# Reordering the pooling branch and the first output projection of a hybrid conv/pool decoder layer

## The edit

`diff` gets an address of its own (it shared one with `ln_sq_t`). VectorE computes branch a's product directly after branch a's convolution, then the difference of pool chunk 0, then the mean of squares of the layer norm, the difference of pool chunk 1, and only then the layer norm's reciprocal and product. GpSimd takes the window sums ahead of the copy of `pc` into `steps`. TensorE turns branches a and b, then multiplies the two pool chunks (each as soon as its difference is there), starts `out0` with branch a's three chunks, turns branch pool and the fifth modulation group, and ends `out0` with the pool chunks and branch b chunk by chunk. ScalarE copies the first four turned blocks ahead of branch b's Silu. The pool jobs move ahead of the two `new_p` jobs in the list of PSUM banks, so that `out0` stands in the bank that `new_b_prompt` had.

```diff
     s("ln_var", "dve")
-    for k in ("new_a_prompt", "new_a_sample", "new_b_prompt", "new_b_sample", "new_p_prompt", "new_p_sample"):
+    for k in ("new_a_prompt", "new_a_sample", "new_b_prompt", "new_b_sample"):
+        b(k, "act")
+    for m in range(CC):
+        b(f"pool{m}", "dve")
+    for k in ("new_p_prompt", "new_p_sample"):
         b(k, "act")
     s("mod4", "dve")
-    for m in range(CC):
-        b(f"pool{m}", "dve")
...
-        diff = at(77.125, "diff", [P, CC, T])
+        diff = at(200, "diff", [P, CC, T])
...
         # GpSimd
-            for buf, written, first, chunks, start, hist in ((ua, ...), (ub, ...), (pc, (act_read, J.read(f"pc{CC - 1}")), ...)):
-                pool.wait_ge(*written)
-                nc.gpsimd.tensor_copy(steps[...], buf[...]).then_inc(steps_ready, 1)
+            pool.wait_ge(ua_done, 2 * CA)
+            take_steps(ua, 0, CA, WA, SA)
+            pool.wait_ge(dve_read, J.read(f"ab{CB - 1}"))
+            take_steps(ub, CA, CB, WB, SB)
...
             # (the window sums of pc0 and pc1 follow)
+            take_steps(pc, CA + CB, CC, WP, SP)
             pool.wait_ge(act_read, J.read("new_p_sample"))
...
         # ScalarE
             copy_rows(4, "mod3")
+            for i in range(4):
+                copy_new(i)
             act.wait_ge(lnn, 1)
             act.wait_ge(ua_done, 2 * CA)
             for m in range(CB):
                 nc.scalar.activation(cat[:, CA + m, :], vb[:, m, :], ACT.Silu, ...).then_inc(cat_b, 1)
-            for i, (name, rows_n, cols) in enumerate((... six blocks ...)):
-                nc.scalar.activation(new_rows[0:rows_n, i, 0:cols], ready(name)[0:rows_n, 0:cols],
-                                     ACT.Copy).then_inc(act_read, 1)
+            copy_new(4)
+            copy_new(5)
...
         # VectorE
             (branch a's convolutions)
-            mean_square(ready("ln_var"), DB, dve_read)
-            dve.wait_ge(ln_rt, 1)
-            chain(nc.vector.reciprocal(rstd[:, :], rstd[:, :]))
-            nc.vector.tensor_tensor(vb[:, :, :], vb[:, :, :], by_token(rstd[:, :], CB), ALU.mult).then_inc(lnn, 1)
             dve.wait_ge(act_read, J.read(f"ba{CA - 1}"))
             nc.vector.tensor_tensor(cat[:, 0:CA, :], va[:, :, :], ba[:, :, :], ALU.mult).then_inc(cat_a, 1)
-            for m in range(CC):
+            def difference(m):
                 dve.wait_ge(win_done, m + 1)
                 (four instructions on diff[:, m], the last counts diff_ready)
-            take_mod(4)
+            difference(0)
+            mean_square(ready("ln_var"), DB, dve_read)
+            difference(1)
+            dve.wait_ge(ln_rt, 1)
+            chain(nc.vector.reciprocal(rstd[:, :], rstd[:, :]))
+            nc.vector.tensor_tensor(vb[:, :, :], vb[:, :, :], by_token(rstd[:, :], CB), ALU.mult).then_inc(lnn, 1)
             for m in range(CC):
                 nc.vector.tensor_scalar(cat[:, CA + CB + m, :], ready(f"pool{m}")[:, 0:T], vecs[:, m, 37:38], None,
                                         ALU.mult).then_inc(dve_read, 1)
+            take_mod(4)
...
         # TensorE
-            pe.wait_ge(steps_ready, 3)
+            pe.wait_ge(steps_ready, 2)
             new_rows_of("a", ua, CA, 0, WA, SA)
             new_rows_of("b", ub, CB, CA, WB, SB)
+            pe.wait_ge(pw_in, 64)
+            for m in range(CC):
+                pe.wait_ge(diff_ready, m + 1)
+                sum_product(f"pool{m}", [(pw[:, m, :], diff[:, m, :])])
+            # out_part(c, ks): the matmuls of out{c} over the chunks ks; first opens the bank, last counts it full
+            pe.wait_ge(wout_in, 16)
+            pe.wait_ge(cat_a, 1)
+            out_part(0, branch_a, first=True)
+            pe.wait_ge(steps_ready, 3)
             new_rows_of("p", pc, CC, CA + CB, WP, SP)
             mod_of(4)
-            pe.wait_ge(pw_in, 64)
-            pe.wait_ge(diff_ready, CC)
-            for m in range(CC):
-                sum_product(f"pool{m}", [(pw[:, m, :], diff[:, m, :])])
-            pe.wait_ge(wout_in, 16)
-            pe.wait_ge(cat_a, 1)
-            pe.wait_ge(cat_b, CB)
             pe.wait_ge(dve_read, J.read(f"pool{CC - 1}"))
-            for c in range(C):
-                sum_product(f"out{c}", [(w_out_sb[:, k, c * P:(c + 1) * P], cat[:, k, :]) for k in range(C)])
+            out_part(0, branch_p)
+            for i, k in enumerate(branch_b):
+                pe.wait_ge(cat_b, i + 1)
+                out_part(0, (k,), last=k == branch_b[-1])
+            for c in range(1, C):
+                out_part(c, range(C), first=True, last=True)
```

More of the change, by code:

```diff
@@ L635, in _, with take_steps @@
             pool.wait_ge(pads, 7)
-            for buf, written, first, chunks, start, hist in (
-                    (ua, (ua_done, 2 * CA), 0, CA, WA, SA), (ub, (dve_read, J.read(f"ab{CB - 1}")), CA, CB, WB, SB),
-                    (pc, (act_read, J.read(f"pc{CC - 1}")), CA + CB, CC, WP, SP)):
-                pool.wait_ge(*written)
+            def take_steps(buf, first, chunks, start, hist):
                 nc.gpsimd.tensor_copy(steps[:, first:first + chunks, :].rearrange("p m (b l) -> p m b l", b=NSEQ),
@@ L778, in _, with copy_new @@
             copy_rows(4, "mod3")
+            def copy_new(i):
+                name, rows_n, cols = (("new_a_prompt", SA, DA), ("new_a_sample", NS, DA), ("new_b_prompt", SB, DB),
+                                      ("new_b_sample", NS, DB), ("new_p_prompt", SP, DC), ("new_p_sample", NS, DC))[i]
+                nc.scalar.activation(new_rows[0:rows_n, i, 0:cols], ready(name)[0:rows_n, 0:cols],
+                                     ACT.Copy).then_inc(act_read, 1)
+            for i in range(4):
+                copy_new(i)
             act.wait_ge(lnn, 1)
@@ L783, in _ @@
                                      scale=vecs[:, m, 35:36]).then_inc(cat_b, 1)
-            for i, (name, rows_n, cols) in enumerate((("new_a_prompt", SA, DA), ("new_a_sample", NS, DA),
-                                                      ("new_b_prompt", SB, DB), ("new_b_sample", NS, DB),
-                                                      ("new_p_prompt", SP, DC), ("new_p_sample", NS, DC))):
-                nc.scalar.activation(new_rows[0:rows_n, i, 0:cols], ready(name)[0:rows_n, 0:cols],
-                                     ACT.Copy).then_inc(act_read, 1)
+            copy_new(4)
+            copy_new(5)
             rsqrt_root(act, 1)
@@ L1608, in new_rows_of, with out_part @@
                     done(ins)
-            pe.wait_ge(steps_ready, 3)
+            pe.wait_ge(steps_ready, 2)
             new_rows_of("a", ua, CA, 0, WA, SA)
             new_rows_of("b", ub, CB, CA, WB, SB)
+            pe.wait_ge(pw_in, 64)
+            for m in range(CC):
+                pe.wait_ge(diff_ready, m + 1)
+                sum_product(f"pool{m}", [(pw[:, m, :], diff[:, m, :])])
+            def out_part(c, ks, first=False, last=False):
+                ps = start(f"out{c}") if first else tile(f"out{c}")
+                for k in ks:
+                    ins = nc.tensor.matmul(ps[:, 0:T], w_out_sb[:, k, c * P:(c + 1) * P], cat[:, k, :],
+                                           start=(k == 0), stop=(last and k == ks[-1]))
+                if last:
+                    done(ins)
+            pe.wait_ge(wout_in, 16)
+            pe.wait_ge(cat_a, 1)
+            branch_a, branch_b, branch_p = range(CA), range(CA, CA + CB), range(CA + CB, C)
+            out_part(0, branch_a, first=True)
+            pe.wait_ge(steps_ready, 3)
             new_rows_of("p", pc, CC, CA + CB, WP, SP)
             mod_of(4)
-            pe.wait_ge(pw_in, 64)
-            pe.wait_ge(diff_ready, CC)
-            for m in range(CC):
-                sum_product(f"pool{m}", [(pw[:, m, :], diff[:, m, :])])
-            pe.wait_ge(wout_in, 16)
-            pe.wait_ge(cat_a, 1)
-            pe.wait_ge(cat_b, CB)
-            pe.wait_ge(dve_read, J.read(f"pool{CC - 1}"))
-            for c in range(C):
-                sum_product(f"out{c}", [(w_out_sb[:, k, c * P:(c + 1) * P], cat[:, k, :]) for k in range(C)])
+            pe.wait_ge(dve_read, J.read(f"pool{CC - 1}"))
+            out_part(0, branch_p)
[4 more added lines that the diff above has]
+                out_part(c, range(C), first=True, last=True)
             ps = start("rms2")
```

## What the kernel has to compute

```python
def decoder_layer(x, c, ...):                      # 256 prompt tokens + 8 x 4 sample tokens = 288
    sh_m, sc_m, g_m, sh_f, sc_f, g_f = split(silu(c) @ w_ada + b_ada, 6)
    h = rms_norm(x, norm_mix_g) * (1 + sc_m) + sh_m
    xa, ca, ba, a_b, g_b, p_c = split(h @ w_in)    # 3*384, 2*384, 256 columns
    ya, na = ba * causal_conv(ca * xa, 3 taps)                          # branch a, 384 wide
    yb, nb = silu(layer_norm(causal_conv(a_b * sigmoid(g_b), 31 taps))) # branch b, 384 wide
    # branch pool, 256 wide: mean over the last 2, 4, 8 or 16 tokens minus the token itself,
    # then a 64 x 64 product in each of 4 groups and a scale
    yc, nc = (einsum(window_mean(p_c) - p_c, pool_w)) * pool_scale
    x = x + g_m * (concatenate([ya, yb, yc]) @ w_out)                   # 1024 x 1024
    h = rms_norm(x, norm_ffn_g) * (1 + sc_f) + sh_f
    x = x + g_f * moe_ffn(h, ...)                  # 64 experts, top 8, one shared expert
    return x, na, nb, nc                           # na, nb, nc: the last input rows of each branch
# depth 1, then a final rms_norm
```

## Baseline

| what | value |
|---|---|
| median of 3 runs | 748.89 us (747.68 to 750.21) |
| the profiled execution's own time | 746.27 us |
| its span in the trace | 744.5 us |
| busy: PE, DVE, ACT, POOL | 639.0 (86%), 294.2 (40%), 147.7 (20%), 73.1 (10%) us |
| mean granted TensorE clock | 0.936 of full speed |
| memory read | 262.68 MB, mean 358 GB/s over the span |
| chain of waits that ended last, by engine | PE 59%, DMA 26%, SP queue 7%, ACT 3%, DVE 2% |

### Profiler output for the unedited kernel

The page is one execution under the profiler, slowest core; times in us unless marked ns, Lnnn a source line. Parts: engine busy times, 40 slices in busy tenths (PEclk is TensorE's granted clock), DMA queues, the critical chain, the costliest instruction groups (busy, mean ns, idle before and its releaser), DMA issues.

```text
span 744.5 us, 11092 instructions
## 1 busy us (share of the span) xinstructions
PE 639.0 (86%) x3962; PEld 357.1 (48%) x3962; DVE 294.2 (40%) x876; ACT 147.7 (20%) x253; POOL 73.1 (10%) x109
## 2 busy tenths in 40 slices
PE   3589998697999999997989999999797689299392
PEld 3357775475974444553534554454333244046141
DVE  2429946234441244353433344344323033123145
ACT  3131113103512212121111122121202011012023
POOL 4000311901010010000100001001000001000000
PEclk9899999699799999999999999999989799699697
DMA  8999653943976999999999999999999999965932
GB/s 274 407 410 398 245 226 124 393 187 146 377 289 234 421 420 419 418 421 409 414 418 420 420 405 416 420 412 422 418 420 418 420 420 421 419 287 212 421 134 64
DMA packets 48107, 260.89 MB, mean 350 GB/s; under 512 B 6629, under 2 KB 10369, under 8 KB 23203
## 3 DMA queue, kind: packets, MB, share of 16 engines
q1 hardware_dynamic: 41750, 248.74, 82.5%
q0 software_dynamic: 5616, 10.42, 3.8%
q10 hardware_dynamic: 685, 1.01, 0.6%
HBM read 262.68 MB, written 4.16 MB: 358 GB/s over the span
## 4 chain that ended last, share of the span: by engine, by line
PE 59%; DMA 26%; SPq 7%; ACT 3%; DVE 2%; issue 2%; POOL 1%; DVEq 0%; ACTq 0%
PE gu_ps L1765 21%; DMA gu_w<-in_w_up 21%; PE y_ps L1797 8%; DMA w_in_sb<-in_w_in 5%; PE y_ps L1570 3%; PE gu_ps L1570 3%; PE bank L1698 3%; PE bank L1570 3%; SPq L530 2%; PE bank L1699 2%; PE gu_ps L1687 2%; PE bank L1512 2%; PE gu_ps L1512 2%; SPq L531 2%; PE y_ps L1512 2%
## 5 line engine op out<-in xcount | busy, mean ns | idle before, releaser
L1765 PE MATMUL gu_ps<-gu_w,xg 128*32 128x512 f32 (+2 forms) x1248 | 215.2, 629 | 41.0 <-DMA gu_w<-in_w_up 40.5
L1765 PEld LDWEIGHTS gu_ps<-gu_w,xg 128*32 128x32 f32 (+2 forms) x1248 | 71.1, 128 | 182.4 <-issue 182.4
L1797 PE MATMUL y_ps<-d_w,hidT 128*32 128x512 f32 (+2 forms) x624 | 105.8, 596 | 0.5 <-ACT hidT L829 0.5
L1202 DVE TENSOR_TENSOR hidg<-silg,gu_ps 128x256 f32<-128x256 f32 x30 | 18.5, 617 | 196.4 <-ACT silg L827 195.3
L1698 PE MATMUL bank<-scat,y_lo 128*128 128x288 f32 x232 | 75.1, 342 | 2.4 <-DVE acc L1363 2.3
L696 POOL DMA_INDIRECT x_rows<-h_rows,slot_i x30 | 32.1, 1070 | 443.6 <-DVE slot_v L1269 439.6
L1363 DVE TENSOR_TENSOR acc<-bank,acc 128x288 f32<-128x288 f32 x120 | 54.5, 457 | 46.6 <-PE bank L1699 42.8
L1699 PE MATMUL bank<-scat,y_hi 128*128 128x288 f32 x232 | 65.5, 297 | 0.0
L1284 DVE SCALAR_TENSOR_TENSOR y_lo<-y_ps,slot_v,y_hi 128x1024 fp32r<-128x1024 f32 x29 | 37.2, 1284 | 52.7 <-ACT y_hi L837 52.7
L837 ACT ACTIVATE y_hi<-y_ps,slot_v 128x1024 fp32r<-128x1024 f32 x29 | 32.3, 1114 | 123.8 <-PE y_ps L1797 123.8
L1797 PEld LDWEIGHTS y_ps<-d_w,hidT 128*32 128x32 f32 (+2 forms) x624 | 31.5, 122 | 50.1 <-issue 49.1
(11 more groups left out here) (368 smaller groups left out, 611.0 us busy)
## 6 DMA issues: line engine op xcount, KB each, us to landing
gu_w<-in_w_gate SPq DMA_DIRECT2D x64, 1024.0 KB, 15.5
gu_w<-in_w_up SPq DMA_DIRECT2D x64, 1024.0 KB, 20.1
d_w<-in_w_down SPq DMA_DIRECT2D x64, 1024.0 KB, 21.8
ada<-in_w_ada SPq DMA_DIRECT2D x6, 4096.0 KB, 20.7
w_in_sb<-in_w_in SPq DMA_DIRECT2D x1, 4608.0 KB, 30.4
w_out_sb<-in_w_out SPq DMA_DIRECT2D x1, 4096.0 KB, 17.7
w_in_sb<-in_w_in SPq DMA_DIRECT2D x1, 3072.0 KB, 37.7
x_keep<-xT SPq DMA_DIRECT2D x1, 1152.0 KB, 6.1
```

What stands on the lines that cost most here:

```text
L1765: ins = nc.tensor.matmul(gu_ps[rows_of_part[t], 0, :], tokens_of(step, t, k), gu_w[part.slot][:, :, k, :], start=(k == 0), stop=(k == C - 1))
L1797: ins = nc.tensor.matmul(y_ps[rows_of_part[t], cols], hidT[:, f, rows_of_part[t]], d_w[part.slot][:, f, cols], start=(f == 0), stop=(f == ...
```

## Expected

The prediction took TensorE's wait on the VectorE-GpSimd-VectorE ring before the output projection as the bound. 748.9 us less 11.2 for out0's earlier end plus 0.7 for half-clocked work gave 738.4 us, range 735.0 to 743.5.

## On the chip

Change in run time: -1.5%.

The median of the changed kernel is 737.69 us (736.1 to 737.99, 4 runs), against 748.80 us (747.68 to 750.21, 4 runs) before: 11.1 us less, ratio 0.9848 with a 95% interval of 0.9831 to 0.9866. The prediction was 738.4 us.

What follows compares the result with a forecast made beforehand.

Steps and rivals of the forecast that it cites:

- a ring: Ahead of the output projection, TensorE empty from 127.8 to 136.8 us, waiting on VectorE's first difference, GpSimd's second sums, VectorE's second difference.
- the second difference's end: VectorE's second pool difference, forecast to end at 128.7 us, after GpSimd's second window sums end near 127.6.
- the layer norm's product: VectorE's layer norm product, forecast at 131.7 us, 3 us later than before the change.
- the scaled pool chunks: The scaled chunks of branch pool, forecast at 132.8 us, after the layer norm's product.
- the last Silu: Branch b's last Silu, forecast at 133.5 us, with three of eight chunks of the first output job done by then.
- Out0's last matmul: End of the first output job on TensorE, forecast near 135.0 us instead of 146.2.
- the 11.2 us: Forecast gain from the first output job's last matmul ending near 135.0 us instead of 146.2.
- the 0.7 us for the clock: Allowance for some half-clocked TensorE work, expected to cost 0 to 3 us and taken as 0.7.
- VectorE ends branch a's product at about 120.3: VectorE's product of branch a, forecast to end right behind the convolution, instead of at 128.7 us.
- the contention between VectorE and GpSimd: GpSimd's first window sums, from near 116.2 us, were expected to slow beside busy VectorE; such operations took up to 4.8 us.
- the end of the first difference: VectorE's first pool difference, let end near 123 us because GpSimd's first sums run beside a busy VectorE.
- TensorE's gaps are now under 2 us each: After the change TensorE was forecast to have only gaps under 2 us, with the clock near 1.00.
- the gain is kept whole: Behind the stage, transfers idle from 160 to 173 us and next weights wait for row5, so the expert stream moves as a whole.

## Afterwards

### Why the prediction was right, and the steps that missed

**The main cause.** The kernel went from 748.8 to 737.7 us because the first output job, out0, ends 10.8 us earlier, counted from ScalarE's copy of pc0, the first chunk of branch pool, where the change begins: VectorE reads out0 19.9 us after that copy instead of 30.7. Two things make this up. TensorE's gap ahead of the pool products shrinks from 9.06 to 2.45 us, and in the profiled execution its clock no longer falls to 0.50 (1.2 GHz): keeping TensorE busy in that gap with 42 useless matmuls in the kernel before took 3.2 us off by position (counted from pc0's copy), 2.9 us by time. The other 7.6 us are the earlier start itself. That split takes the clock's price in the old order as its price in the change; no run held the clock low in the changed order throughout.

**Which part of the change.** The forecast was a ring: VectorE's first difference came behind the layer norm and branch a's product, and GpSimd's second window sums (4.5 us) and the second difference hung on it. This was right. With VectorE's order alone put back, the rest of the change kept, the kernel took 747.2 us, and only 1 to 2 us of the gain stayed. But the ring alone isn't enough either: with only the orders of VectorE and GpSimd taken from the change, it took 745.6 us, 3 us under the kernel before. The prediction let the pool products and out0 find their banks free without saying what frees them. ScalarE's earlier copies of the turned rows do: put back behind the Silu, they made the kernel take 744.0 us, because out0 waited 5.4 us longer for a PSUM bank, with its data long there. With out0 in one piece it took 741.8 us. By position, undoing VectorE's order costs 9.4 us, the copies 6.2 and the split 4.7, 20.3 together where the whole gain is 10.8. They don't add: each of the three brings back a gap of TensorE of 3.3 us or more ahead of out0, and in each trace out0 starts at a clock of 0.50, so that each is charged for the clock as well. GpSimd's order (window sums ahead of the copy of pc) was not taken back alone, so its own share is not shown.

**The times of the steps.** The prediction put the second difference's end, the layer norm's product, the scaled pool chunks and the last Silu at 128.7, 131.7, 132.8 and 133.5 us. Measured, less the 2.25 us by which this execution was late ahead of the change, they came at 128.8, 131.8, 132.7 and 133.5. Out0's last matmul ended at 135.4 instead of 135.0: behind the scaled pool chunks five of its eight chunks were still to come, and they took 2.7 us, so these chunks set its end and not the last Silu. In the forecast's sum the 11.2 us became 10.8 and the 0.7 us for the clock became 0: 10.5 us forecast, 10.8 by position, 11.1 by the medians.

**The first step that missed** is "VectorE ends branch a's product at about 120.3". On the same count it ended at 121.9. The prediction let the contention between VectorE and GpSimd fall on GpSimd's window sums; VectorE paid as well. In the kernel before, the convolution of branch a's second chunk ran alone:

```profile
115.98 0.50 DVE L1025 TENSOR_SCALAR va<-ua,vecs 128x256 f32<-128x256 f32 x2
116.39 1.20 DVE L1021 SCALAR_TENSOR_TENSOR va<-ua,vecs,va 128x256 f32<-128x256 f32 x4
```

In the kernel after, it ran beside GpSimd's sums:

```profile
118.23 1.14 DVE L1038 TENSOR_SCALAR va<-ua,vecs 128x256 f32<-128x256 f32 x2
118.39 0.94 POOL L662 TENSOR_TENSOR win<-pc 128x422 f32<-128x422 f32 x1 [7.92 <-ACT pc L780]
119.28 2.09 DVE L1034 SCALAR_TENSOR_TENSOR va<-ua,vecs,va 128x256 f32<-128x256 f32 x4
119.40 1.09 POOL L665 TENSOR_TENSOR win<-win 64x420 f32<-64x420 f32 x1
120.56 0.76 POOL L666 COPY win<-win 64x408 f32<-64x408 f32 x1
```

VectorE lost 0.64 + 0.89 = 1.5 us, GpSimd 0.5 us (its three steps take 0.89, 0.88 and 0.52 alone). The prediction set 2.7 us between the end of branch a's product and the end of the first difference: the difference's own work, which takes 1.1 us, and 1.6 us of waiting for GpSimd. The wait was 0, as GpSimd's sums ended at 121.3 us of the span and branch a's product at 124.1. So the two errors cancelled, and by that luck the first difference ended at 123.0 on the same count, as forecast. The Trainium skill ("SBUF — State Buffer", section "Who interferes with whom") says that a VectorE instruction with two SBUF inputs contends with a GpSimd instruction that reads SBUF, and that the order of issue decides which of them blocks. The trace agrees for the SCALAR_TENSOR_TENSOR rows, which read two tiles (0.89 us longer), and for GpSimd (0.5 us longer). The TENSOR_SCALAR rows, with ua and a column of vecs as inputs, took 0.64 us longer as well; no run separates what held them.

**The second step that missed** is "TensorE's gaps are now under 2 us each", from which the forecast took a clock near 1.00, with 0.7 us for matmuls at half clock. The wait for the second difference left a gap of 2.45 us. The clock stayed at 1.00 all the same and the cost was 0, but that is partly luck. With ScalarE's copies put back, TensorE did the same work up to this gap and stood in it for the same 2.45 us, and the clock fell 2.1 us into it. With out0 in one piece a later gap grew to 3.3 us, the clock fell 1.3 us into it, and out0 took 6.5 us instead of 3.9. How often the changed kernel's clock falls in its gap is open, as one trace of it was kept. The Trainium skill ("TensorE: Matmul & The Clock Gate", section "What's actually happening") puts it that "the default state is throttled, and activity releases the throttle". The trace agrees: with the gap filled by useless matmuls out0 took 4.1 us.

**What follows the stage.** The forecast was that the gain is kept whole, as the later weights wait for TensorE's row job row5. It was: row5 ended 8.5 us earlier in the profiled executions, and the spans differ by 8.5 us. They differ by less than the medians because the clock was lower between 30 and 60 us in the profiled execution after (0.86 against 0.97), in code that is the same in both.

### What to carry to other kernels

For a job on the critical engine, list everything that it waits for, and for its PSUM bank name the engine and the instruction that free it: with its data 13 us old, out0 still waited for a copy of another block's rows. Where several reorderings close one gap, taking one away can cost much of the gain (9.4, 6.2 and 4.7 us of 10.8 here) while one made alone brings little (3.0 us for VectorE's and GpSimd's orders), so judge them together. When VectorE and GpSimd are made to overlap, charge both: 1.5 us and 0.5 us here for three GpSimd steps.

### What the runs showed of the hardware

With out0 in one piece TensorE stood in a gap of 3.3 us, and its granted clock fell to 0.50 after 1.3 us of it; TensorE had been busy for 2.19 of the 4.65 us ahead. In the kernel before, the clock fell 2.9 us after the last matmul. With ScalarE's copies put back it fell 2.1 us into a gap of 2.45 us, where the changed kernel, with the same work ahead and the same gap, kept 1.00. So in these traces neither the length of a gap nor the work right ahead of it tells by itself whether and when the clock falls. It can also fall in a short wait: with 32 useless matmuls put into the gap of the kernel before it held through a gap of 1.9 us and 1.2 us of pool products, and fell 0.6 us into the wait of 0.8 us ahead of out0. With 39 matmuls there and three more in that last wait it stayed at 1.00.
